# Two blocks of a network on one core: the order of the eight products of a weight tile

## The chip, the core and the metric

One program runs on one core of a Trainium2 chip. The metric is the device time of one execution in microseconds (us). The core's engines that matter here are TensorE (PE: matrix products into PSUM, whose weight loads are shown apart as PEld), VectorE (DVE), ScalarE (ACT) and the DMA queues that SyncE (SP) issues. Inside one product the 128x128 stationary operand is loaded first by a weight load, and the moving operand, 256 or 512 columns, then streams through.

## What is computed

The reference runs two blocks after one another on a sequence of 256 tokens of width 2048, all in float32. The first has a projection of 7184 columns, a gated convolution and a chunked mLSTM, an output projection, and a mixture that gathers 16 expert rows for each of 8 heads and each token. The second has a projection, a gated linear recurrence beside an attention, an output projection, and a gated feed-forward of width 5632. The large dense products are of this kind:

```
proj = h @ w_in[l]                          # (256 x 2048) @ (2048 x 7184)
...
a = h @ w_gate                              # (256 x 2048) @ (2048 x 5632)
...
return (jax.nn.silu(a) * (h @ w_up)) @ w_down
```

## The kernel before

A dense product is made slab by slab. A slab is 512 columns of a weight matrix over the whole depth of 2048. It comes in four units of 512 rows (1 MB each; UNITS is 4), one DMA of SP for each. ACT rounds a unit to fp32r (`wh`, line 467), DVE subtracts that from the unit (`wl`, line 472), so a unit is held as a high and a low part, each in two buffers. The activations are held in the same way: XHL has for each of 16 depth chunks d the 256 high columns (XH) and then the 256 low columns (XL). A product is high by high, high by low and low by high.

A slab can be made token-major (the activations are stationary, 512 weight columns move; `mm_tokens`, lines 642, 644, 646) or channel-major (weights are stationary, tokens move). The wide channel-major form, which the change is about, takes one tile (128 weight columns) and one unit (4 depth chunks c) at a time in `wide_tile`. A tile's bank of PSUM has 512 columns. A long product (line 573) has `wh` stationary and moves the 512 columns of XHL of one chunk, so it fills the whole bank: wh by XH in the left half, wh by XL in the right half. A short product (line 577) has `wl` stationary and moves the 256 columns of XH into the right half. A tile of one unit thus has four long and four short products, each with a weight load of 128 columns of its own. Before the change they stand as two long, two short, two long, two short.

Callers: `pe_cm_wide` for 16 slabs of the two input projections (the list WIDE), and `wide_unit` for the 22 slabs of the feed-forward's gate and up projections (`pe_wide_slab`, in a hardware loop over pairs of slabs), the first two units of the first feed-forward slab left out, which are made by `wide_tokens` with half as many columns in each product (lines 2650 and 2652: 256 and 128). A unit has 4 tiles and a slab 4 units: 16 x 16 tiles in the input projections and 22 x 16 - 8 in the feed-forward, 600 in all, with 2400 long and 2400 short products.

Semaphores around it: PE waits for `lo_full` before a unit's first tile (both parts are there then), and its last product of a unit raises `w_free`, for which ACT waits before it writes the buffer of `wh` anew. At a slab's start PE waits that the PSUM banks are read out (`evac`, `bank_free`). All of these stand outside `wide_tile`.

Other streams of products that the rows show: `first_products` (lines 2327) and `mm_unit` (lines 623 to 627), with 128 weight columns and 256 moving columns; `gate_logits` (lines 2245 and 2247), with 32 to 48 stationary columns and 256 moving; and the down projection (line 2702), with 512 moving columns.

Of the kernel before, what the change touches and what calls it, by code (L numbers as in the profile page):

```python
# [28 lines left out]
DC = D // P  # L29
W = 512  # L30
UC = 4
# [76 lines left out]
def build(nc, inp, out, ctx):  # L108
# [138 lines left out]
    def at(name, kb, shape, dt=F32):  # L247
        return nc.alloc_sbuf_tensor_at(name, [P, *shape], dt, offset=base + int(kb * K))

    raw = [at(f"raw{k}", 8 * k, [UC, W]) for k in range(UNITS)]  # L250
    wh = [at(f"wh{k}", 32 + 8 * k, [UC, W], F32R) for k in range(2)]
    wl = [at(f"wl{k}", 48 + 8 * k, [UC, W], F32R) for k in range(2)]
    wq_early = [at(f"wq_early{k}", kb, [UC, W]) for k, kb in enumerate((32, 48, 40, 56, 80, 88))]
    XHL = at("XHL", 64, [DC, 2, T], F32R)
    XH, XL = XHL[:, :, 0, :], XHL[:, :, 1, :]
# [289 lines left out]
    def wide_out(buf):  # L545
        return PS[:, 4 * buf:4 * buf + 4, :]
# [4 lines left out]
    def low_out(buf):  # L551
        return PS[:, 4 * buf:4 * buf + 4, T:2 * T]
# [8 lines left out]
    def wide_unit(pe, u, buf):  # L561
        for t in range(4):
            m = wide_tile(pe, u, t, buf)
        return m

    def wide_tile(pe, u, t, buf):
        k = u % 2
        o, low = wide_out(buf), low_out(buf)
        x = slice(t * P, t * P + P)
        for pair in ((0, 1), (2, 3)):  # L570
            for c in pair:
                d = u * UC + c
                pe.matmul(o[:, t, :], wh[k][:, c, x], XHL[:, d, :, :].rearrange("p a n -> p (a n)"),  # L573
                          start=d == 0, stop=False, skip_group_check=True)
            for c in pair:
                d = u * UC + c
                m = pe.matmul(low[:, t, :], wl[k][:, c, x], XH[:, d, :], start=False,  # L577
                              stop=d == DC - 1, skip_group_check=True)
        return m

    def pe_cm_wide(pe, s, events, slab):

        for u in range(UNITS):
            pe.wait_ge(lo_full[u % 2], s * 2 + u // 2 + 1)
            for t in range(4):
                if u == 0 and s - 1 in WIDE:
                    pe.wait_ge(S.bank_free, 4 * WIDE.index(s - 1) + t + 1)
                elif u == 0 and t % 2 == 0:
                    pe.wait_ge(evac[t // 2], s // 2)
                m = wide_tile(pe, u, t, 0)  # L590
                if u == UNITS - 1 and t < 3:
                    m.then_inc(S.bank_full, 1)
            m.then_inc(w_free[u % 2], 1)
            for f in events.get((slab, u), ()):
                f()
# [2151 lines left out]
```

## Time and profile before

| | |
|---|---|
| median of 3 runs | 2978.34 us (2977.06 to 2980.2) |
| the profiled execution | 2978.17 us |
| its span, from first to last instruction | 2976.4 us |
| PE busy in the span | 2658.3 us (89%) |
| DVE, ACT, POOL busy | 1745.2, 887.4, 558.4 us |

The span divides into the first block's dense part (up to about 575 us), the expert rows (to about 1740 us), the second block's dense part (to about 2240 us), gate and up projections (to 2726 us) and the down projection. Times of instructions are us from the span's start. "Start" of a product is its start in the record; products overlap, so the distance between two starts tells the pace, and the duration of one (0.28 to 0.40 us) does not.

### The profile page before, as it was taken

To read this page: it belongs to the slowest core of one execution; us is meant where nothing else is said; L and a number is where in the kernel's file an instruction comes from. 1 tells how busy PE (TensorE), PEld (TensorE's weight loads), DVE (VectorE), ACT (ScalarE), POOL (GpSimd) and SP (SyncE) were. 2 spreads that over 40 slices of the span, in tenths; PEclk is the share of its full clock that TensorE was granted. 3 is DMA by queue.
4 is the path that set the end of the run, shared out by engine and by line. 5 is a ranking of instruction groups with operands and counts; after the bars stand their busy time and mean duration, and the time that the engine had idled before them with its cause. 6 is when DMAs were issued, how large, how long until landed. Compare 5 with 4: busy or idle time off the path is not lost.

```text
span 2976.4 us, 30586 instructions
## 1 busy us (share of the span) xinstructions
PE 2658.3 (89%) x11230; PEld 1843.1 (62%) x11230; DVE 1745.2 (59%) x2309; ACT 887.4 (30%) x1033; POOL 558.4 (19%) x533
## 2 busy tenths in 40 slices
PE   8999999887777777777777799999999999999998
PEld 8888788632222222222222247888888888888887
DVE  6657658655555555555555455656565655655445
ACT  4444431111111011111110014534534444444434
POOL 0000003554443433343334330000000000000000
PEclk9999999999999999999999999999999999999999
DMA  7555578999999999999999995554464565555554
GB/s 266 188 181 164 181 271 334 400 421 422 421 421 422 422 422 422 422 422 422 422 422 422 422 392 184 171 169 160 156 221 156 184 189 191 184 190 191 188 192 155
DMA packets 222899, 861.94 MB, mean 290 GB/s; under 512 B 17744, under 2 KB 24288, under 8 KB 149856
## 3 DMA queue, kind: packets, MB, share of 16 engines
q0 software_dynamic: 73728, 536.90, 43.6%
q1 hardware_dynamic: 149088, 323.92, 32.4%
q8 instruction: 54, 0.88, 0.1%
q14 instruction: 29, 0.24, 0.0%
HBM read 858.65 MB, written 2.11 MB: 289 GB/s over the span
## 4 chain that ended last, share of the span: by engine, by line
PE 61%; DMA 31%; DVE 4%; issue 3%; ACT 1%; POOL 0%; POOLq 0%; DVEq 0%; ACTq 0%
DMA vb<-in_peer_v,vidx 28%; PE PS L573 18%; PE PS L577 9%; PE PS L2464 7%; PE PS L2702 7%; PE PS L642 3%; PE PS L646 3%; PE PS L644 3%; PE PS L2408 3%; DVE wl L472 2%; DMA ub<-in_peer_u,uidx 1%; ACT wh L467 1%; DMA raw<-in_peer_v,vidx 1%; PE PS L666 1%; PE PS L2719 1%
## 5 line engine op out<-in xcount | busy, mean ns | idle before, releaser
L2464 PE MATMUL PS<-vb,diag 128*128 128x512 f32 x1920 | 887.5, 607 | 284.5 <-DMA vb<-in_peer_v,vidx 281.9
L472 DVE TENSOR_TENSOR wl<-raw,wh 128x2048 fp32r<-128x2048 f32 x259 | 593.6, 2292 | 581.2 <-ACT wh L467 580.7
L1793 DVE CUSTOM_DVE_ANT_0 ub<-ub,RES 128x2048 f32<-128x2048 f32 x256 | 586.7, 2293 | 497.8 <-DMA ub<-in_peer_u,uidx 490.5
L2464 PEld LDWEIGHTS PS<-vb,diag 128*128 128x128 f32 x1920 | 348.1, 190 | 823.1 <-issue 537.9
L573 PE MATMUL PS<-XHL,wh 128*128 128x512 f32 x2400 | 756.8, 397 | 2.7 <-DVE wl L472 1.9
L467 ACT CAST wh<-raw 128x2048 fp32r<-128x2048 f32 x259 | 494.1, 1908 | 690.5 <-PE PS L577 394.4
L577 PEld LDWEIGHTS PS<-XHL,wl 128*128 128x128 f32 x2400 | 450.8, 188 | 106.6
L577 PE MATMUL PS<-XHL,wl 128*128 128x256 f32 x2400 | 471.7, 278 | 0.0
L918 POOL DMA_INDIRECT ub<-in_peer_u,uidx x256 | 281.7, 1101 | 573.8 <-DVE uidx L1777 460.4
L573 PEld LDWEIGHTS PS<-XHL,wh 128*128 128x128 f32 x2400 | 365.5, 189 | 5.7 <-DVE wl L472 2.9
L918 POOL DMA_INDIRECT vb<-in_peer_v,vidx x240 | 245.1, 1021 | 624.1 <-PE PS L2464 593.6
L1210 ACT ACTIVATE diag<-ident,ew 128x128 f32<-128x128 f32 x247 | 88.8, 396 | 570.0 <-PE PS L2464 565.5
L642 PE MATMUL PS<-wh,XHL 128*128 128x512 f32 x416 | 164.1, 394 | 1.9 <-DVE wl L472 1.3
L646 PE MATMUL PS<-wh,XHL 128*128 128x512 f32 x416 | 162.1, 390 | 0.0
L644 PE MATMUL PS<-wl,XHL 128*128 128x512 f32 x416 | 162.0, 389 | 0.0
L1205 ACT ACTIVATE acts<-dots 128x16 f32<-128x16 f32 x14 | 3.0, 216 | 454.5 <-DVEq L1797 454.5
L2702 PE MATMUL PS<-wh,ah 128*128 128x512 f32 x320 | 124.6, 389 | 1.1 <-DVE al L2167 1.1
L2702 PE MATMUL PS<-wh,al 128*128 128x512 f32 x320 | 124.5, 389 | 0.0
L2702 PE MATMUL PS<-wl,ah 128*128 128x512 f32 x320 | 124.5, 389 | 0.0
L642 PEld LDWEIGHTS PS<-wh,XHL 128*128 128x128 f32 x416 | 78.1, 188 | 19.2 <-DVE wl L472 2.5
L646 PEld LDWEIGHTS PS<-wh,XHL 128*128 128x128 f32 x416 | 78.1, 188 | 16.4
L644 PEld LDWEIGHTS PS<-wl,XHL 128*128 128x128 f32 x416 | 78.2, 188 | 15.7
(428 smaller groups left out, 2124.8 us busy)
## 6 DMA issues: line engine op xcount, KB each, us to landing
raw<-in_w_in SPq DMA_DIRECT2D x112, 1024.0 KB, 5.1
raw<-in_w_ffn_gate SPq DMA_DIRECT2D x44, 1024.0 KB, 5.2
raw<-in_w_ffn_up SPq DMA_DIRECT2D x44, 1024.0 KB, 5.2
raw<-in_w_ffn_down SPq DMA_DIRECT2D x44, 1024.0 KB, 4.8
raw<-in_w_out SPq DMA_DIRECT2D x32, 1024.0 KB, 5.1
raw<-in_peer_wq SPq DMA_DIRECT2D x10, 1024.0 KB, 11.4
wq_early<-in_peer_wq SPq DMA_DIRECT2D x6, 1024.0 KB, 7.4
ub<-in_peer_u,uidx POOLq DMA_INDIRECT x256
```

The lines of the kernel that those rows point to most:

```text
L467: act.copy(wh[u % 2][:], raw[u][:]).then_inc(hi_full[u % 2], 1)
L472: dve.tensor_tensor(wl[u % 2][:], raw[u][:], wh[u % 2][:].bitcast(F32), ALU.subtract).then_inc(lo_full[u % 2], 1)
L573: pe.matmul(o[:, t, :], wh[k][:, c, x], XHL[:, d, :, :].rearrange("p a n -> p (a n)"), start=d == 0, stop=False, skip_group_check=True)
L577: m = pe.matmul(low[:, t, :], wl[k][:, c, x], XH[:, d, :], start=False, stop=d == DC - 1, skip_group_check=True)
L642: pe.matmul(o[:, tb, :], xh[:, d, y], hi[:, c, :], start=u == order[0] and c == 0, stop=False, skip_group_check=True)
L644: pe.matmul(o[:, tb, :], xh[:, d, y], lo[:, c, :], start=False, stop=False, skip_group_check=True)
L646: m = pe.matmul(o[:, tb, :], xl[:, d, y], hi[:, c, :], start=False, stop=u == order[-1] and c == UC - 1, skip_group_check=True)
L918: pool.indirect_dma_start(buf[:], None, table, bass.IndirectOffsetOnAxis(ap=idx[:, k:k + 1], axis=0),).then_inc(sem, 16)
L1793: dve.tensor_tensor_reduce(ub[k % RING][:], ub[k % RING][:], RES[:, tb, :], 1.0, 0.0, ALU.mult, ALU.add, dots[:, tb, k:k + 1]).then_inc(S. ...
L2408: m = pe.matmul(cm_out(j % 2)[:, t, :], wq_buf(j, u)[:, c, t * P:t * P + P], XF[:, d, :], start=d == 0 and t % 2 == 0, stop=d == DC - 1, s ...
L2464: m = pe.matmul(PS[:, 4 * tb + b, :], diag[:, k, :], vb[k % RING][:, b * W:(b + 1) * W], start=False, stop=False, skip_group_check=True)
L2702: m = pe.matmul(o, x[k][:, y], w[k][:, b, :], start=first and u == 0 and n == 0, stop=False, skip_group_check=True)
```

## The change

Inside `wide_tile` the loop over the two pairs of chunks is taken away. The four long products of a tile now follow one another, then the four short ones. Each product keeps its operands, its PSUM columns and its start and stop flags; the last product of a tile is the same one as before, and no wait or signal is touched.

```
-        for pair in ((0, 1), (2, 3)):
-            for c in pair:
-                d = u * UC + c
-                pe.matmul(o[:, t, :], wh[k][:, c, x], XHL[:, d, :, :].rearrange("p a n -> p (a n)"),
-                          start=d == 0, stop=False, skip_group_check=True)
-            for c in pair:
-                d = u * UC + c
-                m = pe.matmul(low[:, t, :], wl[k][:, c, x], XH[:, d, :], start=False,
-                              stop=d == DC - 1, skip_group_check=True)
+        for c in range(UC):
+            d = u * UC + c
+            pe.matmul(o[:, t, :], wh[k][:, c, x], XHL[:, d, :, :].rearrange("p a n -> p (a n)"),
+                      start=d == 0, stop=False, skip_group_check=True)
+        for c in range(UC):
+            d = u * UC + c
+            m = pe.matmul(low[:, t, :], wl[k][:, c, x], XH[:, d, :], start=False,
+                          stop=d == DC - 1, skip_group_check=True)
         return m
```

## Rows read from the trace of the kernel before

**Rows 1.** The page, busy time by engine, and the granted clock in 40 slices.
```profile
PE 2658.3 (89%) x11230; PEld 1843.1 (62%) x11230; DVE 1745.2 (59%) x2309; ACT 887.4 (30%) x1033; POOL 558.4 (19%) x533
...
PEclk9999999999999999999999999999999999999999
```

**Rows 2.** The page, costliest groups: busy, mean ns | idle before, releaser.
```profile
L573 PE MATMUL PS<-XHL,wh 128*128 128x512 f32 x2400 | 756.8, 397 | 2.7 <-DVE wl L472 1.9
...
L577 PE MATMUL PS<-XHL,wl 128*128 128x256 f32 x2400 | 471.7, 278 | 0.0
...
L573 PEld LDWEIGHTS PS<-XHL,wh 128*128 128x128 f32 x2400 | 365.5, 189 | 5.7 <-DVE wl L472 2.9
```

**Rows 3.** Busy time in 2310 to 2710 us, line 573, then line 577.
```profile
2310.00:2710.00 400.00, 360.64 (x1150) 174.82 (x1149) 1.00 0.59 188
```
```profile
2310.00:2710.00 400.00, 225.54 (x1149) 215.65 (x1148) 1.00 0.59 188
```

**Rows 4.** Who waited for whom, 2310 to 2720 us: total us, times, longest.
```profile
ACT wh L467 <- PE PS L577: 220.7, 74, 3.7
DVE wl L472 <- ACT wh L467: 160.0, 74, 3.3
```

**Rows 5.** Timeline of PE in the gate and up projections: start us, us, instruction.
```profile
2300.13 0.63 PE L573 MATMUL PS<-XHL,wh 128*128 128x512 f32 x2
2300.59 0.39 PE L577 MATMUL PS<-XHL,wl 128*128 128x256 f32 x2
2300.82 0.62 PE L573 MATMUL PS<-XHL,wh 128*128 128x512 f32 x2
...
2302.91 0.40 PE L573 MATMUL PS<-XHL,wh 128*128 128x512 f32 x1
```

**Rows 6.** Timeline of PE, long token-major products right behind short ones.
```profile
2034.24 0.40 PE L577 MATMUL PS<-XHL,wl 128*128 128x256 f32 x2
2034.47 0.40 PE L642 MATMUL PS<-wh,XHL 128*128 128x512 f32 x1
2034.71 0.40 PE L644 MATMUL PS<-wl,XHL 128*128 128x512 f32 x1
2034.94 0.39 PE L646 MATMUL PS<-wh,XHL 128*128 128x512 f32 x1
2035.17 0.40 PE L642 MATMUL PS<-wh,XHL 128*128 128x512 f32 x1
2035.40 0.39 PE L644 MATMUL PS<-wl,XHL 128*128 128x512 f32 x1
```

**Rows 7.** Chain of waits in the down projection: start us, us, what.
```profile
2733.25 212.44 PE PS L2702 x936
```

**Rows 8.** Timeline of PE, short products alone, first and last of 17 starts.
```profile
42.32 0.28 PE L625 MATMUL PS<-XHL,wh 128*128 128x256 f32 x1
...
44.24 0.28 PE L627 MATMUL PS<-XHL,wl 128*128 128x256 f32 x1
```

**Rows 9.** Timeline of PE, first of 32 gate products, and what follows them.
```profile
1873.31 0.28 PE L2245 MATMUL PS<-XHL,wf_hl 128*40 128x256 f32 x1
...
1877.02 0.63 PE L573 MATMUL PS<-XHL,wh 128*128 128x512 f32 x2
```

**Rows 10.** Timeline of PE, products of 256 and 128 columns in turn; 26 starts.
```profile
2239.99 0.33 PE L2650 MATMUL PS<-XHL,wh 128*128 128x256 f32 x1
2240.16 0.22 PE L2652 MATMUL PS<-XHL,wl 128*128 128x128 f32 x1
2240.22 0.33 PE L2650 MATMUL PS<-XHL,wh 128*128 128x256 f32 x1
...
2242.99 0.34 PE L2650 MATMUL PS<-XHL,wh 128*128 128x256 f32 x1
```

**Rows 11.** Timeline of PE, a wide tile right behind a long token-major stream.
```profile
157.98 0.39 PE L646 MATMUL PS<-wh,XHL 128*128 128x512 f32 x1
158.21 0.62 PE L573 MATMUL PS<-XHL,wh 128*128 128x512 f32 x2
158.66 0.40 PE L577 MATMUL PS<-XHL,wl 128*128 128x256 f32 x2
```

## The prediction

> **What bounds the kernel now.** I read the page first: PE is busy for 89% of the span, at the granted clock of the upper of its two levels (2.4 GHz) in every slice [rows 1]. That is an average over stages, so the second thing to read is the stage in which the changed products run. They are 2400 long and 2400 short ones, and PE sat idle before them for 2.7 us in all [rows 2]. In the gate and up projections, which are 344 of the 600 tiles, PE is busy without a hole for 400 us on these two lines alone [rows 3], and the waits of that stretch are ACT's for PE (220.7 us) and DVE's for ACT (160.0 us) [rows 4]; PE waits for nobody. So in these tiles the end is set by PE's own pace, from one product's start to the next. The splits on ACT and DVE follow PE. What a tile gains or loses is gained or lost by the whole program, 600 times: no other engine is close enough to take it back, and none can give more. The stage of the expert rows holds none of these products and only begins earlier or later.
>
> The third thing to read is the pace. A duration doesn't tell it, since products overlap: 397 ns for a long and 278 ns for a short one [rows 2] would make 2.7 us a tile, and a tile takes half of that. Distances between starts do. In 400 us there are 1150 long and 1149 short products [rows 3], so 1149.5 / 4 = 287.4 tiles, 1.392 us each. Two tiles in the timeline agree: 2302.91 - 2300.13 = 2.78 us. In it two longs take 0.46 to 0.47 us and two shorts 0.23 [rows 5]. A tile is therefore 4 x 0.2325 = 0.930 us of longs and the remaining 0.462 us of shorts, 0.1155 each.
>
> **The change, part by part.** It removes nothing and adds nothing: the same 4800 products, 4800 weight loads, operands, banks and flags. No DMA is moved past a queue. The wait for the unit's low part stands ahead of the tile as before, so the low part is not wanted earlier or later than it is waited for. The last product of the tile is the same, so ACT gets its buffer and the readers of PSUM get their banks after the same number of products; these edits cost nothing, and the cover is ACT's wait of 3 us per split [rows 4], which would have to be used up first. What is left is the pace of a long that follows a second and third long, and of a short that follows a second and third short. Before the change no long of line 573 stands third in a row, except by way of other forms, and no short of line 577 either. So these distances are bounded from other streams.
>
> Longs. Lower bound of the distance: a stream of longs alone runs at 212.44 / 936 = 0.227 us [rows 7]; upper bound: what they take now, 0.2325. Which of them holds in third and fourth place? The token-major products show it, for they too have 128 stationary and 512 moving columns and come right behind two shorts: the five starts 2034.47, 2034.71, 2034.94, 2035.17 and 2035.40 make four distances of 0.93 us together [rows 6]. That is 0.2325 each, exactly what four longs of a tile take today. The distance does come down to 0.227, but later than a run of four lasts. I take 0 for the longs; at the lower bound for all four it would be 4 x (0.227 - 0.2325) = -0.022 us a tile.
>
> Shorts. Of the four distances behind shorts (the last leads to the next tile), two are of the kind that a tile has now, the first behind a long and the one that leads to a long, and I leave them at 0.1155. Two are new. Upper bound: shorts alone, with the same 128 weight columns and 256 moving columns, run at (44.24 - 42.32) / 16 = 0.120 us [rows 8]. Lower bound: today's 0.1155, which two other streams bear out. The gate products, 256 columns but with smaller weights, run 32 in a row at (1877.02 - 1873.31) / 32 = 0.116 [rows 9]. And where 256 and 128 columns take turns, 13 pairs take 3.00 us, 0.1154 per product, although the distance alternates between 0.17 and 0.06 [rows 10]: a pair has 384 columns against 512 in two shorts and takes the same time, so it is not the columns that set this pace. It looks like the pace of the weight loads, one per 0.115 us. Nearest in form is the 0.120, nearest in place the 0.1155 (behind longs); four are too few to say that the pace of an endless run is reached, and I take the middle, 0.1178: +0.0023 us for each of two distances, +0.0045 a tile, call it +0.005.
>
> Sum: 0 for longs, +0.005 us for shorts, times 600 tiles, +3.0 us. The profiled execution took 2978.17 us (span 2976.4 and 1.8 around it), which lies 0.17 us under the median of the three runs; 2978.17 + 3.0 = 2981.2 us, +0.1%.
>
> The Trainium skill has a formula for the distance, in "TensorE: Matmul & The Clock Gate", section "Back-to-back issue gap": columns divided by 2.4 GHz and 2.5 ns on top, 216 and 109 ns here, and thus 1.30 us for a tile in any order. By it the change would be worth exactly nothing, 2978.2 us. The trace is 7% above it, 1.392 us, and its excess depends on what came before, so the rows decide here.
>
> **The rivals.**
>
> *Slower: four shorts in a row run out of loaded weights.* A long leaves time under it in which the next weights can be loaded, and a short leaves next to none; that loads run ahead shows in the distance of 0.06 us behind a product of 128 columns, in which no load at the pace of 0.115 fits [rows 10]. Two shorts live on what the longs before them put by; the third and fourth have nothing left. Then the shorts go at 0.120 from the second on, 3 x 0.0045 = +0.0135 us, and the longs behind them find the loads late and pay the first step of the run in rows 6 (0.24 instead of 0.2325) once more, +0.0075: together +0.021 a tile, +12.6 us, 2990.8 us. For it: 0.120 is the one rate measured with these operands [rows 8]. Against it: shorts at 0.1155 are already at the pace of the loads, and in the gate products 32 in a row stay there [rows 9]. It decides from +0.010 us a tile (+6 us) on.
>
> The same page of the Trainium skill, sections "Back-to-back issue gap" and "LDWEIGHTS (loading the stationary operand)", says that both the load and the product set the pace, and gives 107 ns for a load of 128 columns. That is about as long as 256 columns take to stream, and it is a rule against this change; by that, the trace agrees that loads count (0.1154 per product where a third fewer columns stream).
>
> *Faster: long runs settle.* If the excess of a long over 0.227 belongs to the change of kind, from short to long, and is paid once per run, the tile pays it once and not twice. A wide tile that comes behind a stream of longs has its two longs at (158.66 - 158.21) / 2 = 0.225 us [rows 11]. First long 0.2325, three at 0.227, shorts as now: -0.0165 us a tile, -9.9 us, 2968.3 us. Against it: rows 6, where it takes more than four longs to get there.
>
> *It changes nothing.* Shorts stay at 0.1155 through all four: 2978.2 us. This can't be told from the forecast by a measurement.
>
> **How the numbers follow.** A measurement of this kernel tells about 0.2% (6 us, which is 0.010 us a tile) from no change. The forecast, shorts between their two bounds and longs as now, gives from 2978.2 (nothing) to 2983.6 us (two distances at 0.120), and I give it, with the case that nothing changes, 0.69; the slower rival 0.18; the faster one 0.13, below the slower, since rows 6 speak against it directly and the slower one has a measured rate on its side. The cases of one sign hold most of it, and the forecast's bounds with the two rivals' near halves make the range: from 2970.5, where longs of a tile save 0.013 us, to 2988, where +0.016 is lost. Faster by over 0.2%: 0.13, within 0.2%: 0.69, slower by over 0.2%: 0.18.
>
> **What the profile after would show.** Each tile is one row of four longs and one of four shorts in the timeline. Right: about 0.93 us from the first long to the first short, 0.462 to 0.471 from there to the next long, and 1148 to 1150 longs in the same 400 us less 2 to 4. Longs wrong: 0.907 to 0.915 us. Shorts wrong: 0.475 us or more. PE's idle time before line 573 stays under 5 us, and ACT and DVE keep their waits. Wrong altogether would be the sum if PE began to wait, for PSUM or for the low parts, or if the granted clock fell; nothing in the rows of before leads there.

## The result and the profile after

The changed kernel takes 2983.13 us (median of 22 runs, 2980.31 to 2986.09), the kernel before 2978.34 us (22 runs): 4.8 us more, a ratio of 1.0017 with an interval of 1.0011 to 1.0022. The forecast was 2981.2 us, so the direction and the order of magnitude hold, and the loss is 1.6 times the +3.0 us of the sum. The interval leaves no room for the rival that nothing changes.

The lines of `wide_tile` moved up by one or more: the long product is line 572 now and the short one 576. The busy time and the granted clock of the page, then the costliest groups, to be held against [rows 1, 2]:

```profile
PE 2663.6 (89%) x11230; PEld 1849.8 (62%) x11230; DVE 1745.4 (59%) x2309; ACT 887.5 (30%) x1033; POOL 559.2 (19%) x533
...
PEclk9999999999999999999999999999999999999999
...
L572 PE MATMUL PS<-XHL,wh 128*128 128x512 f32 x2400 | 657.6, 395 | 2.4 <-DVE wl L472 1.7
...
L576 PE MATMUL PS<-XHL,wl 128*128 128x256 f32 x2400 | 381.6, 281 | 0.0
```

The busy time of line 572 fell from 756.8 to 657.6 us although the kernel became slower. Nothing was saved there: products of one group that overlap are counted once, and now four overlap where two did. The pace has to be read from starts. The same 400 us as in [rows 3], line 572 and then line 576 (us, PE busy and count, weight loads busy and count, clock, DMA):

```profile
2310.00:2710.00 400.00, 311.23 (x1142) 194.91 (x1141) 1.00 0.59 187
```
```profile
2310.00:2710.00 400.00, 181.35 (x1140) 174.95 (x1140) 1.00 0.59 187
```

1141 of each kind make 285.25 tiles, 1.402 us each against 1.392. The timeline of PE has a row for each run of four (start us, us, instruction):

```profile
2302.64 1.09 PE L572 MATMUL PS<-XHL,wh 128*128 128x512 f32 x4
2303.57 0.64 PE L576 MATMUL PS<-XHL,wl 128*128 128x256 f32 x4
2304.05 1.09 PE L572 MATMUL PS<-XHL,wh 128*128 128x512 f32 x4
2304.98 0.63 PE L576 MATMUL PS<-XHL,wl 128*128 128x256 f32 x4
```

Four longs take 2303.57 - 2302.64 = 0.93 us, as many as in [rows 5] in the two digits of that view, and four shorts take the rest of the 1.402, 0.472 us, against 0.462 before. The starts of single products, which the trace holds to the nanosecond, divide the loss more exactly. These are mean distances from each product's start to the next in the same 400 us:

| us | behind longs | sum | behind shorts | sum |
|---|---|---|---|---|
| before, two and two | 0.233, 0.233, twice | 0.932 | 0.1146, 0.1158, twice | 0.461 |
| after, four and four | 0.234, 0.235, 0.232, 0.228 | 0.929 | 0.1175, 0.1196, 0.1188, 0.1183 | 0.474 |

(A tile is 1.393 and 1.403 us by these starts, both 0.001 more than by the counts, since a stretch also counts a product that only reaches into it. The difference, 0.010, is the same.) So the shorts lose 0.013 us a tile and the longs give 0.003 back. PE waits for nobody in that stretch; the waits are the same two as in [rows 4], each a little longer:

```profile
ACT wh L467 <- PE PS L576: 223.6, 74, 3.8
DVE wl L472 <- ACT wh L467: 161.2, 73, 3.4
```

Where the time went: the last product of `wide_tokens` starts at 2246.2 us before and at 2246.9 after, the first of the down projection at 2726.5 and 2730.7. Those are the first and last columns of starts in the views of two lines (min/median/max duration in ns, then first to last start), before and after:

```profile
L2652 PE MATMUL PS<-XHL,wl x64: 220/222/225, 2229.5 to 2246.2; 128*128 128x128 f32 x64
...
L2702 PE MATMUL PS<-wh,ah x320: 389/389/468, 2726.5 to 2944.8; 128*128 128x512 f32 x160
```
```profile
L2651 PE MATMUL PS<-XHL,wl x64: 220/222/225, 2230.3 to 2246.9; 128*128 128x128 f32 x64
...
L2701 PE MATMUL PS<-wh,ah x320: 389/389/467, 2730.7 to 2949.0; 128*128 128x512 f32 x160
```

The gate and up projections took 480.3 us and take 483.8, +3.5, which is 344 tiles by 0.010 us. What comes before them ends 0.7 us later; the wide tiles of the input slabs, stretch by stretch of starts, lose 1.4 us in it. The profiled spans differ by 2980.6 - 2976.4 = 4.2 us.

### The profile page after: what moved, and what is told of

Same layout as the page of the kernel before. It is cut to its first block, busy times and chain, and to the rows that moved or that the text cites. A ratio compares the mean times of both kernels' runs of the same rounds, so it can differ in the third digit from the quotient of the medians.

```text
span 2980.6 us, 30586 instructions
## 1 busy us (share of the span) xinstructions
PE 2663.6 (89%) x11230; PEld 1849.8 (62%) x11230; DVE 1745.4 (59%) x2309; ACT 887.5 (30%) x1033; POOL 559.2 (19%) x533
## 4 chain that ended last, share of the span: by engine, by line
PE 62%; DMA 30%; issue 3%; DVE 3%; ACT 1%; POOL 0%; POOLq 0%; DVEq 0%; ACTq 0%
DMA vb<-in_peer_v,vidx 28%; PE PS L572 18%; PE PS L576 9%; PE PS L2463 7%; PE PS L2701 7%; PE PS L641 3%; PE PS L645 3%; PE PS L643 3%; PE PS L2407 3%; DVE wl L472 1%; DMA ub<-in_peer_u,uidx 1%; PE PS L665 1%; DMA raw<-in_peer_v,vidx 1%; ACT wh L467 1%; PE PS L2718 1%
## 5 line engine op out<-in xcount | busy, mean ns | idle before, releaser
L572 PE MATMUL PS<-XHL,wh 128*128 128x512 f32 x2400 | 657.6, 395 | 2.4 <-DVE wl L472 1.7
L572 PEld LDWEIGHTS PS<-XHL,wh 128*128 128x128 f32 x2400 | 410.1, 189 | 60.1 <-DVE wl L472 2.7
L576 PEld LDWEIGHTS PS<-XHL,wl 128*128 128x128 f32 x2400 | 368.0, 189 | 51.1
L576 PE MATMUL PS<-XHL,wl 128*128 128x256 f32 x2400 | 381.6, 281 | 0.0
```

## The experiments

Three theories stood against each other. *Loads*: the weight loads set the pace of shorts, and longs give them time to run ahead. *Runs*: a stream of one kind has a settled pace (0.227 us for longs, 0.120 for shorts), and each passage from shorts to longs costs a fee, paid over the next five longs, part of which the first shorts behind longs give back. *PSUM or borders*: what counts is the bank or column that is written, or the border of a tile. Tiles below are in the gate and up projections, from the counts in the same 400 us (1600 us divided by the count of longs) if nothing else is said. The ratio behind a time is taken over all its runs and need not be the quotient of the two medians.

**The two parts apart.** Four and four in the feed-forward alone, and in the input slabs alone; the rest is two and two. The core of the first, against the kernel before (the second has the two orders exchanged):

```
         for t in range(4):
-            m = wide_tile(pe, u, t, buf)
+            m = four_tile(pe, u, t, buf)
         return m
...
-        for c in range(UC):
-            d = u * UC + c
-            pe.matmul(o[:, t, :], wh[k][:, c, x], ...
+        for pair in ((0, 1), (2, 3)):
+            for c in pair:
+                d = u * UC + c
+                pe.matmul(o[:, t, :], wh[k][:, c, x], ...
```

> Four and four in the feed-forward's slabs alone (344 tiles), two and two in the input slabs. If the loss is 0.010 us for each tile wherever it stands: 344 x 0.010 = +3.4 us against before, about 2981.5 us, the stage of gate and up projections 483.6 us as after the change against 480.1. Rival, the loss comes from the input slabs, where PE reads events between units: +1 us or less, 2979.

> The other part: four and four in the 256 tiles of the input slabs, two and two in the feed-forward. 0.010 us for each tile: +2.6 us at most, some of it lost where other products break the pattern (the stages of the changed kernel show +1.0 and +0.9): about +2 us, 2980, and 480 us for the gate and up projections. Rival, all of the loss is here: +5 us, 2983.

Measured: 2982.14 us in the feed-forward alone (1.0013, 1.0004 to 1.0022, against 2978.10), 2979.45 in the input slabs alone (1.0007, 0.9998 to 1.0016). The gate and up projections take 2730.5 - 2246.8 = 483.7 us in the first and 2729.2 - 2248.9 = 480.3 in the second, by the same two starts:

```profile
L2666 PE MATMUL PS<-XHL,wl x64: 220/222/225, 2230.2 to 2246.8; 128*128 128x128 f32 x64
...
L2716 PE MATMUL PS<-wh,ah x320: 387/389/467, 2730.5 to 2948.9; 128*128 128x512 f32 x160
```
```profile
L2666 PE MATMUL PS<-XHL,wl x64: 220/223/226, 2232.2 to 2248.9; 128*128 128x128 f32 x64
...
L2716 PE MATMUL PS<-wh,ah x320: 388/389/467, 2729.2 to 2947.5; 128*128 128x512 f32 x160
```

+4.0 and +1.4 us add up to about the whole, +4.8. The loss belongs to the tile; that it came from the input slabs is out. The share of the input slabs is not clear of noise in the times. In the profiles it is there: their 256 wide tiles lose 1.4 us by starts, in this run as in the changed kernel, unevenly, from nothing to 0.010 us a tile in one stretch or another.

**Runs of four across the border of tiles.** Two longs, four shorts, two longs in each tile (against the kernel before).

```
-        for c in range(UC):
-            ...
-        for c in range(UC):
-            ...
+        for c, long in ((0, 1), (1, 1), (0, 0), (1, 0), (2, 0), (3, 0), (2, 1), (3, 1)):
+            d = u * UC + c
+            if long:
+                m = pe.matmul(o[:, t, :], wh[k][:, c, x], ...
+            else:
+                m = pe.matmul(low[:, t, :], wl[k][:, c, x], ...
```

> Two long, four short, two long in a tile, so that runs of four longs stretch across the border of two tiles and the bank changes in the middle of a run of longs, where the changed kernel has it between shorts and longs. Both theories, of the loads and of the runs, look at the order of kinds alone: 1.403 us a tile as after the change, about 2983 us. Rival, what costs is the step to a new bank or the wait at a unit's border behind four shorts: 1.393 us as before, about 2978.

Measured: 2982.98 us (1.0015, 1.0006 to 1.0024, against 2978.24), 1141 longs in 400 us, 1.402 us a tile. The border and the new bank are not it: runs of four cost the same where they do not begin with a tile.

```profile
2310.00:2710.00 400.00, 311.34 (x1141) 195.03 (x1142) 1.00 0.58 187
```

**Shorts into both halves of the bank**, in the changed order.

```
-            m = pe.matmul(low[:, t, :], wl[k][:, c, x], XH[:, d, :], start=False,
+            m = pe.matmul((low, high_out(buf))[c % 2][:, t, :], wl[k][:, c, x], XH[:, d, :], start=False,
```

> The changed order, but shorts add in turn to the right and the left half of the bank (the low part's product of two of four chunks lands in the left half of the sum, which changes what is summed and not the work). Theory that four shorts in a row are slow since each adds to the columns that the one before has just written: distances fall from 0.1185 to 0.1155 or less and the tile to 1.39. If loads and streaming set the pattern: 1.403 us stays.

Measured: 2982.72 us (one run), 1141 longs in 400 us, 1.402. That shorts add to columns that the short before has just written is not it either.

```profile
2310.00:2710.00 400.00, 311.32 (x1141) 195.00 (x1142) 1.00 0.59 187
```

**Long runs: 16 longs, then 16 shorts in a unit of the feed-forward** (against the kernel before).

```
         for t in range(4):
-            m = wide_tile(pe, u, t, buf)
+            for c in range(UC):
+                d = u * UC + c
+                pe.matmul(o[:, t, :], wh[k][:, c, t * P:t * P + P], ...
+        for t in range(4):
+            for c in range(UC):
+                d = u * UC + c
+                m = pe.matmul(low[:, t, :], wl[k][:, c, t * P:t * P + P], ...
         return m
```

> In the feed-forward's slabs alone (344 of 600 tiles, 86 units) all 16 longs of a unit lead and its 16 shorts follow; the input slabs stay two and two as before. Theory of the runs: longs 0.930 + 12 x 0.227, shorts 0.474 + 12 x 0.120, a unit 5.57 us against 4 x 1.393 = 5.57 before and 5.61 with four and four: nothing against before, 2978 us. Theory of the loads: shorts as slow as alone, 0.120, longs no quicker than in runs of four (0.2323 on average): a unit 5.64 us, 86 x +0.065 = +5.6 us against before, 2984.

Measured: 2977.82 us (0.9997, 0.9988 to 1.0006). Timeline of PE:

```profile
2402.19 2.08 PE L572 MATMUL PS<-XHL,wl 128*128 128x256 f32 x16
2404.10 3.82 PE L567 MATMUL PS<-XHL,wh 128*128 128x512 f32 x16
2407.76 2.08 PE L572 MATMUL PS<-XHL,wl 128*128 128x256 f32 x16
2409.67 2.68 PE L567 MATMUL PS<-XHL,wh 128*128 128x512 f32 x11
```

A unit takes 2409.67 - 2404.10 = 5.57 us, its longs 3.66 and its shorts 1.91. The theory of the runs had 5.57 (3.654 and 1.914), that of the loads 5.64. At the settled pace 16 longs would be 16 x 0.227 = 3.63 and 16 shorts 1.92, so a passage to longs costs some 0.03 us once, and the shorts give back 0.01. By single starts the longs' fee is paid over the first five and all later ones stand at 0.227; behind the first short the distance is 0.113, behind the second 0.119 and behind all later ones 0.120. The theory of the runs fits here, and by it longer runs win the loss back because the fee is paid once in 32 products. The next runs show that it isn't the whole account.

**Long and short in turn**, throughout (against the changed kernel) and then in the feed-forward alone.

```
         for c in range(UC):
             d = u * UC + c
             pe.matmul(o[:, t, :], wh[k][:, c, x], XHL[:, d, :, :].rearrange("p a n -> p (a n)"),
                       start=d == 0, stop=False, skip_group_check=True)
-        for c in range(UC):
-            d = u * UC + c
             m = pe.matmul(low[:, t, :], wl[k][:, c, x], XH[:, d, :], start=False,
                           stop=d == DC - 1, skip_group_check=True)
```

> A tile's products in turn, long, short, long, short, in place of two and two or four and four. Theory of the loads (a short's distance is the pace of the weight loads, and a long gives them time to run ahead): every short has a long just before and behind it, so a pair takes 0.233 + 0.112 us, a tile 1.380 us against 1.393 before; 600 x -0.013 = -8 us against before, about 2970.5. Theory of the runs (a stream of one kind has its own settled pace, 0.227 or 0.120, and each step from shorts to longs costs a fee spread over the next five longs, while shorts behind longs get part of it back): each long pays the first step, 0.233, each short gets the first refund, 0.113: 1.384 us a tile, -5.5 us, about 2973. Rival, only the third and fourth short of a run cost more: nothing against before, 2978.3.

> Long and short in turn in the feed-forward's slabs alone, where the run of that order throughout had 1.386 us a tile; two and two elsewhere, where it lost 1.4 us in each of the two input projections. If the pace of an order is its own: 344 x -0.007 = -2.4 us against before, 2975.9. If it depends on the phase that earlier products leave behind, the feed-forward may run at 1.40 as the input slabs did, +2 us or more: 2980.

Measured: 2977.65 us throughout (1.0006, 0.9997 to 1.0015) and 2976.48 in the feed-forward alone (1.0001, 0.9993 to 1.0010). Neither is told from the kernel before. The medians hide two paces. Of the 12 runs of the second, eight took 2975.0 to 2976.8 us and four 2984.4 to 2986.5, at the same granted clock; of the first, eight took 2976.3 to 2979.0 and three 2984.4 to 2985.9. The profiles show both. Counts of longs in 400 us, throughout and in the feed-forward alone:

```profile
2310.00:2710.00 400.00, 400.00 (x1155) 216.32 (x1155) 1.00 0.59 190
```
```profile
2310.00:2710.00 400.00, 400.00 (x1133) 212.71 (x1132) 1.00 0.58 186
```

1600 / 1155 = 1.385 us a tile, and 1600 / 1133 = 1.412, for the same instructions in the same loop. Within the first profile both occur: in an input slab eight pairs take 2022.84 - 2020.02 = 2.82 us, 1.41 a tile.

```profile
2020.02 0.40 PE L572 MATMUL PS<-XHL,wh 128*128 128x512 f32 x1
2020.26 0.28 PE L574 MATMUL PS<-XHL,wl 128*128 128x256 f32 x1
2020.37 0.40 PE L572 MATMUL PS<-XHL,wh 128*128 128x512 f32 x1
...
2022.84 0.40 PE L572 MATMUL PS<-XHL,wh 128*128 128x512 f32 x1
```

So the order does not fix the pace alone: there are two repeating patterns, and something else picks one. The second expectation allowed for a phase that earlier products leave behind; what picks is not shown, and it can differ from one execution of the same kernel to the next. The theory of the runs does not have it.

**Narrower shorts: 192 columns, in fours and in twos** (the tokens left out are named in the expectations; the edited line is the same in both).

```
-            m = pe.matmul(low[:, t, :], wl[k][:, c, x], XH[:, d, :], start=False,
+            m = pe.matmul(low[:, t, 0:192], wl[k][:, c, x], XH[:, d, 0:192], start=False,
```

> The changed kernel, but each short product of line 576 moves 192 columns in place of 256; the low part's product for tokens 192 to 255 is left out. Theory of the loads: the pace of four shorts in a row is that of the loads, so their distances stay at 0.117 to 0.120 us and the tile at 1.40. Rival, the shorts' pace is columns and a fixed part for each product (256 / 2.4 + 13 ns): 64 columns less are 0.027 us each, 0.107 us a tile, 1.296 us, -64 us for the program.

> Two and two as before the change, but each short moves 192 columns in place of 256 (the low part's product for tokens 192 to 255 is left out), beside the same in fours (1.367 us a tile, shorts 0.086, 0.113, 0.113, 0.112). Theory of the loads, with one load ahead at most: behind each product whose streaming is shorter than a load the next start waits for the load, so a second short and the long behind it come 0.113 after, and pairs have two such of four products as fours have: 1.36 us, no better than fours. Loads that run further ahead: pairs of longs put by enough for two shorts, 0.093 each: 1.31 us. If the columns and a fixed part set the pace: 1.29 us.

Measured: 2965.18 and 2959.22 us (one run each). Timeline of PE in fours, then in twos:

```profile
2400.14 0.59 PE L576 MATMUL PS<-XHL,wl 128*128 128x192 f32 x4
2400.57 1.10 PE L572 MATMUL PS<-XHL,wh 128*128 128x512 f32 x4
2401.51 0.58 PE L576 MATMUL PS<-XHL,wl 128*128 128x192 f32 x4
2401.93 1.10 PE L572 MATMUL PS<-XHL,wh 128*128 128x512 f32 x4
```
```profile
2400.21 0.64 PE L573 MATMUL PS<-XHL,wh 128*128 128x512 f32 x2
2400.69 0.37 PE L577 MATMUL PS<-XHL,wl 128*128 128x192 f32 x2
2400.89 0.64 PE L573 MATMUL PS<-XHL,wh 128*128 128x512 f32 x2
...
2402.93 0.41 PE L573 MATMUL PS<-XHL,wh 128*128 128x512 f32 x1
```

In fours a tile is 1.36 to 1.37 us. The four shorts take 0.42 to 0.43, where columns and a fixed part would make 4 x 0.093 = 0.37: they are held up. By single starts the distance behind the first is 0.086 us and behind each of the others 0.112 to 0.113. The loads, which stayed at 128 columns, are the likeliest cause, but no run made columns and weights smaller together, so that is not shown. In twos, two tiles take 2402.93 - 2400.21 = 2.72, 1.36 each, as expected of loads at most one ahead, though the program is 6 us shorter than in fours, which was not expected. And a tile did become shorter by 0.04 us, which the theory of the loads did not expect in fours. If the loads are the floor, it lies at 0.113 us, below the 0.118 of the full shorts: 192 columns reach it and 256 columns, settled at 0.120, do not.

**Half as many weight columns in the shorts, in fours and in twos** (the same line in both).

```
-            m = pe.matmul(low[:, t, :], wl[k][:, c, x], XH[:, d, :], start=False,
+            m = pe.matmul(low[0:64, t, :], wl[k][:, c, t * P:t * P + 64], XH[:, d, :], start=False,
```

> Four and four as after the change, but the shorts have 64 weight columns in place of 128 (the low part's product for the other 64 output channels of each tile is left out); 256 columns move as before. Theory of the loads: a load half as long, some 0.06 us, can't hold up a short, so shorts fall from 0.1185 to 0.113 or less and the tile from 1.403 to 1.38 or less. Rival, a short's distance is its columns and a fixed part whatever the load: 0.1185 and 1.403 stay.

> Two and two with 64 weight columns in the shorts, the partner of the run in fours. Theory of the loads: with short loads the order no longer matters, the two tiles are within 0.003 us of each other. Rival: the 0.010 us between two and two and four and four stay.

Measured: 2975.26 us in fours and 2984.29 in twos (one run each). Counts of longs in 400 us, fours and then twos:

```profile
2310.00:2710.00 400.00, 312.70 (x1155) 196.28 (x1155) 1.00 0.59 190
```
```profile
2310.00:2710.00 400.00, 358.32 (x1138) 173.82 (x1138) 1.00 0.58 186
```

1.385 us a tile in fours, 1.406 in twos: the order's effect is twice as large as in the change and has the other sign. Each is one execution, but the sign is not an accident of one stage: in all 26 stretches of wide tiles in the input slabs the twos are slower than in the kernel before, and the fours faster. In fours the theory of the loads is near (1.38 or less was expected), but the twos contradict it and every rival: with half the load they are slower by 0.014 than with the whole (1.392). That a lighter load makes a tile slower fits neither loads nor fees. It would fit repeating patterns whose total depends on how loads and products fall together; no run shows that directly.

## Why the prediction was right

**What bounds the kernel.** Right: PE is idle before its longs for 2.4 us, ACT and DVE wait for it as before, and the loss of a tile comes through to the end: +3.5 us in the gate and up projections for 344 tiles.

**Longs.** Right but for a little: the sum had 0, and the longs of a tile took 0.929 us in place of 0.932. The third and fourth begin to come down (0.232 and 0.228) and are not yet at 0.227, as [rows 6] showed on another form; the run of 16 pays its 0.03 once and is settled behind the fifth.

**Shorts.** That shorts in a longer run go slower, between the pace of pairs and the 0.120 of shorts alone, was right. The size and the places were not: the term of +0.0045 us a tile measured +0.013. The step that failed is leaving two of the four distances at 0.1155 because today's tile has such ones. All four rose, to 0.1186 on average. Nor does the place behind a long fix the first one: it is 0.1146 in pairs, 0.1175 in fours and 0.1133 in runs of 16.

**The total is closer than its terms, by luck.** The tile lost 0.010 us, just over the 0.009 that two distances at 0.120 would have cost, the most that the forecast allowed, and at the +0.010 from which the prediction gives the slower rival the result. That +4.8 us still lies inside its bounds has two reasons outside the sum: the longs gave 0.003 back, and the input slabs lost less than the rest. 600 x 0.010 is 6.0 us; the input slabs gave +1.4 us instead of 2.6. Other products break up the tiles there, which may be why; no run tested it. The prediction's own signs are mixed in the same way: the longs' 0.93 us and the idle time are as named, the shorts' 0.472 lies between the 0.471 that it called right and the 0.475 that it called wrong, and 1142 longs in the 400 us are fewer than the 1148 to 1150, less 2 to 4, that it named.

**The rivals.** The slower one would have cost 12.6 us, by shorts at 0.120 from the second on (+0.0135 a tile) and a late load for the next long (+0.0075). The first part came in size, spread over four distances instead of three; the second did not, for the longs paid nothing. Its cause, loads that run out, is made likely for 192 columns and not shown for 256: half the load made the fours faster and the twos slower. Longs that settle within four did not occur, beyond the 0.003 us. The Trainium skill's rule ("TensorE: Matmul & The Clock Gate", "Back-to-back issue gap") that the load and the product both set the pace agrees with the runs where the product has 192 columns (0.42 us for four, not 0.37), but it is not shown to be the price of this change. For that rule the prediction read a third fewer columns from [rows 10]; 384 columns against 512 are a quarter fewer, and the reading stands.

**What stays open.** The runs place the loss in the order of longs and shorts inside a tile and rule out borders, banks, the columns written and the input slabs. They don't show why two and two with full weights comes to 1.392 and four and four to 1.402, or why with half weights it is 1.406 and 1.385. No run took the phase between loads and products in hand, and the profile shows starts and not the reason for one.

## What to carry to other kernels

Where PE never waits, a reordering of products with different lengths was worth a few thousandths of a microsecond each here, and its sign could not be argued from loads and columns; read the distance between starts in the stage, over hundreds of products and by their place in the run, and try the order. Run it more than a few times: one order had two paces. Busy time of a line is no guide: here it fell by 99 us while the kernel lost 5. Distances taken from a pattern belong to that pattern: leave none of them standing when the pattern changes. And where a forecast of a sum comes out, hold each term against its own measurement: here one was three times too small, and two effects outside it hid that.

## What the runs showed of the hardware that was not expected

The same instructions in the same order ran at 1.385 or 1.412 us a tile, at a granted clock of 1.00 in both, and kept that pace for hundreds of microseconds; the program then took about 2976 or 2985 us. A product with half the weight columns made the tile slower in twos (1.406 against 1.392) and faster in fours (1.385 against 1.402), in one execution of each. Settled streams with 128 weight columns were regular: 0.227 us for 512 columns and 0.120 for 256 (the run of 16 longs and 16 shorts), at a granted clock of 1.00, which is columns at 2.4 GHz and 0.013 us on top in both.
